# Moving the first weight differences of a gated feed-forward from VectorE to GpSimd, and a gate buffer with them, in a decoder-layer kernel

### What is the reference?

```python
y = jax.nn.sigmoid(ga) * (oa @ w_proj_a) + jax.nn.sigmoid(gb) * (ob @ w_proj_b)
x = x + y @ w_out

h2 = rmsnorm(x, norm2)
x = x + (jax.nn.silu(h2 @ w_ffn_gate) * (h2 @ w_ffn_up)) @ w_ffn_down   # D_FF = 2816
```

### What does the change do?

1. `t_first` goes: the eight differences of the first two pairs are made by GpSimd (`t_add`, which was there for the later pairs), in the order j = 2, 3, 5, 6 with p = 0 and 1 in turn, behind its last step of the second norm and before its first `y_mult`.
2. `gl` moves down by half a KB (164.5 to 164 KB from the base of the shared memory), and GpSimd's first two gate loads move from before the third barrier to behind it.
3. The loads of the next weight pair take the loop's own condition in the first pass too: `wr` of p = 0 is loaded again when the remainder of (0,6) is done, not when that of (0,4) and the difference for (0,6) are; that of p = 1 likewise.
4. On VectorE, `variance(1, 1, 7)` goes ahead of `s1_lo(5, 11)`, and the two large subtractions into `f21` and `s2f` go behind the products and `first_lo` that are shown. One wait of ScalarE is dropped.

```diff
--- before.py
+++ after.py
@@ -213,7 +213,7 @@
     xk = at(100 * KB, "xk", [P, NT, D])
     y_hi = [at((132 + 16 * xh) * KB, f"y_hi{xh}", [P, 4, HALF], F32R) for xh in range(2)]
     y_lo = [at((140 + 16 * xh) * KB, f"y_lo{xh}", [P, 4, HALF], F32R) for xh in range(2)]
-    gl = at(658 * KB // 4, "gl", [P, 2, 2, HALF])
+    gl = at(164 * KB, "gl", [P, 2, 2, HALF])
     wout = at(2 * NK * S + 9 * S + 2 * S // 4 + S + to_tail + 4 * S, "wout", [P, 4, 2, 1024], F32R)
     f12 = at(64 * KB, "f12", [P, 4, HALF])
     f11 = at(72 * KB, "f11", [P, 4, HALF])
@@ -548,21 +548,13 @@
             store_x2(tt)
 
         def ffn_io(i, first=False, last=False):
-            if first:
-                sp.wait_ge(wlo_done, wn(0, 4))
-                sp.wait_ge(t_done, t_num(0, 6))
-            elif not last:
+            if not last:
                 sp.wait_ge(wlo_done, wn(2 * i, 6))
-            if not last:
                 load_wr(i + 1, 0)
             if not first:
                 store_sums(i - 1)
-            if first:
-                sp.wait_ge(wlo_done, wn(1, 4))
-                sp.wait_ge(t_done, t_num(1, 6))
-            elif not last:
+            if not last:
                 sp.wait_ge(wlo_done, wn(2 * i + 1, 6))
-            if not last:
                 load_wr(i + 1, 1)
             sp.wait_ge(y_done, Y0 + i + 1)
             store_y(i, 0)
@@ -835,11 +827,10 @@
             src = gd[2 * i + f]
             pool.dma_start(gl[:, xh, :, :], src[:, :, HALF * xh:HALF * xh + HALF]).then_inc(gl_in[xh], 16)
         pool.wait_ge(kv_ready, 8 * H)
-        pool.wait_ge(stage_lo, 8)
+        leave_phase(pool)
+        enter_phase(pool, 3)
         load_gates(0, 0)
         load_gates(0, 1)
-        leave_phase(pool)
-        enter_phase(pool, 3)
         for tt in range(NT):
             pool.dma_start(xk[:, tt, :], x_t[:, tt, :]).then_inc(xk_in[tt // 4], 16)
         for w in range(2, 4 * NC_IT):
@@ -885,6 +876,20 @@
             pool.wait_ge(sum_pool, SP0 + 4 * i + 3)
             pool.tensor_tensor(sq[:, 2, :], a12, sq[:, 1, :], ALU.subtract).then_inc(sum_pool, 1)
 
+        pool.wait_ge(down_ready, J0 + 16)
+        for e in range(2):
+            pool.wait_ge(wr_in[e], 16)
+            t_add(e, e, 2)
+        for e in range(2):
+            pool.wait_ge(t_done, t_num(e, 2))
+            t_add(e, e, 3)
+        for e in range(2):
+            pool.wait_ge(wlo_done, wn(e, 2))
+            pool.wait_ge(t_done, t_num(e, 3))
+            t_add(e, e, 5)
+        for e in range(2):
+            pool.wait_ge(wlo_done, wn(e, 3))
+            t_add(e, e, 6)
         y_mult(0, 1)
         y_mult(0, 2)
         t_adds(2, 0, 1)
@@ -1323,7 +1328,6 @@
         act.wait_ge(down_ready, J0 + 16)
         first_hi(2)
         act.wait_ge(prod, done(0, 0))
-        act.wait_ge(ssq_done, 2 * NT)
         act.copy(p1b[:, 0, :], ab(True, 0)).then_inc(p1_done, 1)
         turned(6)
         s1_hi(6)
@@ -1907,24 +1911,6 @@
             else:
                 dve.tensor_tensor(t, ab(e == 0, 6), p1, ALU.add).then_inc(evac, 1)
 
-        def t_first(p, j):
-
-            b11, b12 = wr[:, p, 0:4, 0:P], wr[:, p, 0:4, P:2 * P]
-            b21, b22 = wr[:, p, 4:8, 0:P], wr[:, p, 4:8, P:2 * P]
-            t = {j_: tq[:, t_place(p, j_), :].rearrange("p (kt n) -> p kt n", n=P) for j_ in (2, 3, 5, 6)}
-            x, y = {2: (b12, b11), 3: (b22, t[2]), 5: (b22, b12), 6: (b21, t[3])}[j]
-            if j == 2:
-                dve.wait_ge(wr_in[p], 16)
-                dve.wait_ge(down_ready, J0 + 16)
-            if j == 3:
-                dve.wait_ge(t_done, t_num(p, 2))
-            if j == 5:
-                dve.wait_ge(t_done, t_num(p, 3))
-                dve.wait_ge(wlo_done, wn(p, 2))
-            if j == 6:
-                dve.wait_ge(wlo_done, wn(p, 3))
-            dve.tensor_tensor(t[j], x, y, ALU.subtract).then_inc(t_done, 1)
-
         for tt in range(NT):
             down_add(J0, 2 * tt)
             if tt:
@@ -1941,13 +1927,11 @@
             if tt == 7:
                 s1_sum(5)
                 s2_lo(4, 10)
+        variance(1, 1, 7)
         s1_lo(5, 11)
-        variance(1, 1, 7)
         first_lo(2)
         normed2(7)
         s2_lo(5, 12)
-        t_first(0, 2)
-        t_first(1, 2)
         s1_sum(6)
         first_lo(3)
         s1_lo(6, 13)
@@ -1957,28 +1941,21 @@
         s2_lo(7, 16)
         first_lo(4)
         first_lo(5)
-        t_first(0, 3)
-        t_first(1, 3)
         dve.wait_ge(prod, done(1, 1))
         dve.wait_ge(sig_done, G0 + 1)
         dve.tensor_tensor(yq(0), ab(False, 0), sg[:, 0, :], ALU.mult).then_inc(y_done, 1)
+        first_lo(6)
+        dve.tensor_tensor(f21[:, :, :], f11[:, :, :], f21[:, :, :], ALU.subtract).then_inc(sum_dve, 1)
+        first_out(0, 2)
         dve.wait_ge(sum_dve, 8)
         dve.wait_ge(ah_done, 16)
-        first_lo(6)
+        dve.tensor_tensor(s2f[:, :, :], f12[:, :, :], s2f[:, :, :], ALU.subtract).then_inc(sum_dve, 1)
         first_lo(7)
-        dve.wait_ge(al_done, 16)
-        dve.tensor_tensor(f21[:, :, :], f11[:, :, :], f21[:, :, :], ALU.subtract).then_inc(sum_dve, 1)
-        dve.tensor_tensor(s2f[:, :, :], f12[:, :, :], s2f[:, :, :], ALU.subtract).then_inc(sum_dve, 1)
-        first_out(0, 2)
         first_out(1, 2)
         a_lo(4, s2f, 16)
         first_lo(8)
         first_out(0, 3)
         first_lo(9)
-        t_first(0, 5)
-        t_first(1, 5)
-        t_first(0, 6)
-        t_first(1, 6)
         a_lo(5, f21, 18)
         first_out(1, 3)
         first_lo(10)
```

### What does the profiler show before the change?

The page is one execution under the profiler, slowest core; times in us unless marked ns, Lnnn a source line. Parts: engine busy times, 40 slices in busy tenths (PEclk is TensorE's granted clock), DMA queues, the critical chain, the costliest instruction groups (busy, mean ns, idle before and its releaser), DMA issues. The chain is left out here.

```text
span 1904.9 us, 26501 instructions
## 1 busy us (share of the span) xinstructions
PE 1817.5 (95%) x8612; PEld 1506.0 (79%) x8612; DVE 1131.0 (59%) x1960; ACT 722.2 (38%) x1446; POOL 553.1 (29%) x654
## 2 busy tenths in 40 slices
PE   5999999999999799999997999999999999999999
PEld 4888878878877687878785888877888888888887
DVE  6552752752753856657586554587556555665786
ACT  5342342343243325353536213354333333334443
POOL 2211221221322605242422000005556555620120
PEclk9999999999999999999999999999999999999999
DMA  5111222212211211111024423223232323178764
GB/s 150 45 56 59 67 66 68 66 55 68 67 56 56 67 40 38 46 33 55 17 83 140 168 79 111 88 89 120 96 107 91 120 96 107 69 246 316 265 208 174
DMA packets 155026, 187.98 MB, mean 99 GB/s; under 512 B 9168, under 2 KB 105712, under 8 KB 154432
## 3 DMA queue, kind: packets, MB, share of 16 engines
q1 hardware_dynamic: 142352, 150.30, 24.3%
q0 software_dynamic: 7984, 28.29, 4.5%
q10 hardware_dynamic: 4608, 8.39, 1.1%
HBM read 144.59 MB, written 42.35 MB: 98 GB/s over the span
## 5 line engine op out<-in xcount | busy, mean ns | idle before, releaser
L2135 PE MATMUL bank<-act_hi,w_hi 128*128 128x512 f32 x1080 | 434.4, 402 | 4.0 <-DVE act_lo L1769 3.6
L2137 PE MATMUL bank<-act_hi,w_lo 128*128 128x512 f32 x1080 | 423.0, 392 | 0.0
L2136 PE MATMUL bank<-act_lo,w_hi 128*128 128x512 f32 x1080 | 422.1, 391 | 0.0
L2135 PEld LDWEIGHTS bank<-act_hi,w_hi 128*128 128x128 f32 x1080 | 203.9, 189 | 46.0 <-DVE act_lo L1769 4.2
L2137 PEld LDWEIGHTS bank<-act_hi,w_lo 128*128 128x128 f32 x1080 | 203.6, 188 | 43.9
L2136 PEld LDWEIGHTS bank<-act_lo,w_hi 128*128 128x128 f32 x1080 | 204.2, 189 | 39.7
L2135 PE MATMUL bank<-ca,wq 128*128 128x512 f32 x528 | 206.2, 391 | 7.6 <-DVE wq L1880 5.3
L2137 PE MATMUL bank<-ca,wq 128*128 128x512 f32 x528 | 205.5, 389 | 0.0
L2136 PE MATMUL bank<-ca,wq 128*128 128x512 f32 x528 | 205.5, 389 | 0.0
L1452 DVE TENSOR_TENSOR w_lo<-w_raw,w_hi 128x1024 fp32r<-128x1024 f32 x80 | 99.3, 1245 | 66.6 <-ACT w_hi L938 63.5
L2135 PEld LDWEIGHTS bank<-ca,wq 128*128 128x128 f32 x528 | 99.1, 188 | 30.8 <-issue 4.7
(11 more groups left out here) (353 smaller groups left out, 3516.7 us busy)
## 6 DMA issues: line engine op xcount, KB each, us to landing
w_raw<-in_w_in SPq DMA_DIRECT2D x60, 512.0 KB, 3.8
rawd<-in_w_ffn_down SPq DMA_DIRECT2D x99, 256.0 KB, 4.9
rx<-y_scratch SPq DMA_DIRECT2D x77, 256.0 KB, 4.3
wr<-in_w_ffn_gate SPq DMA_DIRECT2D x11, 1024.0 KB, 5.4
wr<-in_w_ffn_up SPq DMA_DIRECT2D x11, 1024.0 KB, 5.4
y_scratch<-sq SPq DMA_DIRECT2D x11, 1024.0 KB, 4.3
y_scratch<-yq SPq DMA_DIRECT2D x33, 256.0 KB, 2.0
gate_scratch<-gbuf ACTq DMA_DIRECT2D x32, 256.0 KB, 2.1
```

Source lines behind the costliest of these rows:

```text
L2135: pe.matmul(ps, lhs_hi, rhs_hi, start=first, stop=False, skip_group_check=onto)
L2136: pe.matmul(ps, lhs_hi, rhs_lo, start=False, stop=False, skip_group_check=onto)
L2137: return pe.matmul(ps, lhs_lo, rhs_hi, start=False, stop=last, skip_group_check=onto)
```

### How fast was the old version?

| | before |
|---|---|
| median of 3 runs | 1905.13 us (1904.43 to 1906.43) |
| profiled execution: its own time, its span | 1906.43 us, 1904.9 us |
| TensorE busy, share of the span | 1817.5 us, 95% |
| VectorE busy | 1131.0 us, 59% |
| ScalarE busy | 722.2 us, 38% |
| GpSimd busy | 553.1 us, 29% |
| 1035 to 1050 us: TensorE busy, granted clock | 12.01 of 15 us, 0.77 |
| 1251 to 1282 us: TensorE, VectorE, GpSimd busy | 27.37, 26.90 and 1.09 of 31 us |
| 1282 to 1312 us: TensorE, VectorE, GpSimd busy | 26.71, 27.72 and 9.79 of 30 us |

### What did the forecast say?

TensorE was taken to bound the kernel, so only its waits counted: 4 (gates) - 2 (relief) + 2.5 (slowing beside GpSimd) + 1 (late weights) = +5.5 us, 1910.6 us, with an 8 in 10 range of 1906.0 to 1915.0.

### What happened to the run time?

The edit cost 0.83% of the run time.

The changed kernel takes 1920.58 us (median of 4 runs, 1919.56 to 1922.32), the kernel before 1904.78 us in the same comparison: a ratio of 1.0083, with a 95% interval of 1.0065 to 1.0100. It is slower by 15.8 us where +5.5 us was forecast, and lies above the range.

A forecast was written before the change was run, and what follows sets the result against it.

The forecast's parts named there:

- The sign: Whole kernel: slower by 5.5 us, with chances of 0.70 for slower, 0.22 for same and 0.08 for faster.
- gates that land late (+4 us): Third barrier: gate loads issued only behind it shift the merge, so TensorE stands still 3.3 us, then some 0.6 us more.
- weights that are fetched late (+1 us): Feed-forward's start: weights of (2,0), fetched only after the remainder of (0,6), cost +1 us.
- differences on GpSimd that slow VectorE (+0.5 us with the relief): Feed-forward's start: GpSimd's differences slow a nearly full VectorE, +2.5 us, against about -2 us from waits taken away.
- 4.7 us for the loads to land: Third barrier: gate loads issued behind it land 4.7 us later by the median, shifting the whole merge by about that.
- 1.4 us of slack: Third barrier: first merge ends at 1047.81, TensorE takes that bank again at 1049.18, which leaves 1.4 us.
- 0.6 us at the next bank: Bank after the first merge: TensorE waits some 0.6 us more, since the second merge follows the first on VectorE.
- the cover of the load: Before (2,0): three products (8 us) hide nearly no more than the 5.4 us landing with the split; +1 us.
- 2.5 of mutual slowing: Feed-forward's start: splits beside GpSimd took up to 1.77 us, not 0.69; +2.5 us, mostly before the product (0,2).
- 2 of relief: Feed-forward's start: VectorE, rid of eight differences, spares TensorE waits of 1.37 and 0.7 us; about -2 us.
- the waits of 1.37 and 0.69 us: Feed-forward's start: TensorE's wait right behind the four differences of j = 5 and 6, and the next, both to go.
- The other side of the prediction: Gates land in 2 us, inside the slack, and GpSimd hardly slows VectorE: about 1902 us; chance of faster 0.08.

### Why was the prediction wrong?

The sign was right, and each of the three costs that were forecast is there: gates that land late (+4 us), weights that are fetched late (+1 us), differences on GpSimd that slow VectorE (+0.5 us with the relief). Each was sized too small, and TensorE's clock was left out. Undone one after the other in the changed kernel, the late gates give 6.8 us (1920.58 to 1913.79 us), the late weights 6.7 us (to 1907.12 us), and 2.2 us are left over the kernel before (1904.89 us): the differences on GpSimd and VectorE's new order. The main cause of the 15.8 us is thus that the change lets two groups of loads, the gates and the next pair's weights, start later: together 13.5 us. By these medians the weights were missed by most.

**The gates: +4 us was predicted, 6.8 to 8.5 us measured.** Moved alone in the kernel before, the two gate loads behind the barrier cost 8.5 us (1913.42 against 1904.89 us); put back in the changed kernel, they give 6.8 us. `gl` moved by its half KB together with them in both. The prediction took 4.7 us for the loads to land, the median of all such loads, less 1.4 us of slack, and 0.6 us at the next bank. In the changed kernel's trace the wait is 8.19 us. The first load took 6.6 us from its issue until ScalarE went on (1.9 us more than assumed; these two loads had a median of 5.9 us in the kernel before, too). Then ScalarE loaded its table for 1.28 us, which the prediction did not see: before, this stood at 1039.57 us, ahead of the barrier, and was hidden; the load of the table now waits for the data, too. And TensorE came to the bank 1.5 us sooner (1047.70 instead of 1049.18 us). 3.3 + 1.9 + 1.3 + 1.5 = 8.0 us; at the next bank there was no wait. The step that failed is the size of the delay: a median over 16 loads was put in for one load behind a barrier, and the instructions between landing and use were not counted. ScalarE: Activation LUTs in the Trainium skill, under "What ACT_TABLE_LOAD costs", gives about 1283 ns for such a load, whichever set; the trace agrees (1.28 us).

The slack of 1.4 us was that of one execution. In the trace of the kernel before TensorE ran at the lower of its two levels (granted clock 0.50, 1.2 GHz) from 1038.0 to 1044.1 us, behind a wait of 3.61 us; in the changed kernel's, behind a wait of 3.64 us, only from 1038.5 to 1041.3 us, and its way from that wait to the bank took 10.3 instead of 11.2 us. In the three other traces with early gates the first merge ended 0.2 to 0.4 us before TensorE came to the bank, and one of these, the kernel before with only the differences moved to GpSimd, has the same code up to there.

**What was left out: TensorE's clock.** The prediction counted waits only. After the wait of 8.19 us the granted clock was 0.50 for 6.1 us, which cost about 2.8 us more; in the start of the feed-forward the mean clock was 0.92 instead of 1.00, and the same 222 matmuls were busy 4.5 us longer. Over the whole span TensorE's busy time grew by 6.7 of 16.2 us. The rows of the kernel before did show this: behind its wait of 3.61 us at the third barrier fourteen matmuls ran at 0.50. In the start of the feed-forward the 4.5 us are the most that the clock can have cost. The kernel before had a wait of 2.96 us there at a clock of 1.00; with the gates alone loaded late, that stage had the same code and the same wait, eight matmuls behind it ran at the lower level, and the stage still took 57.1 us, as later waits were shorter.

**The late weights: +1 us was predicted, 6.7 us measured by the medians and 5.0 us by the traces.** (In what follows (p, j) is the product j of the weight pair p.) With the early condition put back (gates early in both) the median fell from 1913.79 to 1907.12 us, and the stretch from the first product to the eviction of (2,2) from 64.4 to 59.4 us. The step that failed is the cover of the load. The prediction put the remainder of (0,6), which releases the load, right behind the product (1,4), so that three products (8 us) would cover 5.4 us of load and the split. In the changed kernel's trace VectorE ended it only at 1310.0 us, in the course of (1,5), since it had larger splits to do first; the products still to run ended at about 1314.5 us and covered 4.5 us. The load let ScalarE go on 5.3 us after its issue, and the two splits followed. TensorE waited 2.26 us, and its clock fell to 0.76 on average in the 7 us around that wait.

**The differences on GpSimd: +0.5 us was predicted (2.5 of mutual slowing less 2 of relief), 2.5 us measured.** Moved alone, they give 1907.42 against 1904.89 us (interval of the ratio 1.0003 to 1.0023, or 0.6 to 4.4 us). The mechanism was right on both sides: the waits of 1.37 and 0.69 us are gone, and beside GpSimd's differences VectorE's operations take about 1 us longer (in the changed kernel 1.74 instead of 0.69 us, 2.28 instead of 1.28 us). The place was another than forecast: the slowing fell on one operation that TensorE waits for, the last row of the second norm (`xn`), and the wait before (0,2), where the prediction put most of it, stayed at 2.95 us. With the differences moved alone, waits of 1.86 us for that row, of 1.41 us behind it and of 2.16 us before (0,4) stood in place of the two that went (at these points the kernel before waited 0.25, 0.42 and 0.94 us): TensorE's idle time rose from 6.93 to 8.66 us, and its busy time by 1.1 us. Rows of the changed kernel, and then one of the kernel before, show what VectorE does not lose beside GpSimd, and what GpSimd loses:

```profile
1290.12 3.27 POOL L848 TENSOR_TENSOR tq<-wr,tq 128x512 f32<-128x512 f32 x1 [0.63 <-DVE wq L1884]
...
1292.17 0.68 DVE L1901 TENSOR_TENSOR ps<-bank,p1b 128x512 f32<-128x512 f32 x1
...
1292.77 2.77 DVE L1952 TENSOR_TENSOR s2f<-f,s2f 128x2048 f32<-128x2048 f32 x1
```

```profile
1329.87 1.28 POOL L857 TENSOR_TENSOR tq<-wr 128x512 f32<-128x512 f32 x1 [4.01 <-DVE wq L1880]
```

The addition from a PSUM bank (`ps<-bank,p1b`) takes 0.68 us, as ever, in the middle of a difference on GpSimd of 3.27 us; the subtraction behind it, of two operands in SBUF, takes 2.77 us instead of the 2.28 us of the kernel before, and GpSimd's difference itself is longer than the 1.28 us of one in the kernel before, during which VectorE ran nothing. SBUF — State Buffer in the Trainium skill, under "Who interferes with whom", says that VectorE contends with a GpSimd instruction that reads SBUF when it has two SBUF inputs, and does not with at most one outside its two-port modes; both of VectorE's rows agree.

**The other side of the prediction,** gates that land in 2 us and a VectorE that GpSimd hardly slows (about 1902 us), failed in both conditions: 6.6 us to go on, and about 1 us more for each split and norm row beside GpSimd. The range, 1906.0 to 1915.0 us, was too narrow above: both late loads were priced too low, and no term stood for the clock.

### What carries over to other kernels?

A load that moves behind a barrier costs its whole way from issue to use, with the table load and the in-order work between, and not the median landing time of its line; look for what used to be hidden ahead of the barrier. Take a slack from more than one trace: the 1.4 us here were 0.2 to 0.4 us in three others. Price a new wait of TensorE with the slower matmuls that may follow it: here 2.8 us behind a wait of 8.19 us. A difference that moves to GpSimd slows VectorE's work on two SBUF operands beside it, and gains nothing where TensorE waits for that work. Before a reload is tied to a later step, read from the trace when that step really ends: here at 1310.0 us, in the course of (1,5), and not right behind (1,4).

### What did the runs show of the hardware beyond that?

The length of the last wait alone does not tell whether TensorE's clock falls. The same wait of 2.96 us, before (0,2), with the same code around it, was followed by a granted clock of 1.00 in the kernel before and by eight matmuls 0.43 us apart when the gates alone were loaded late. In the changed kernel shorter waits were followed by the lower level: one of 2.26 us before (2,0), after which eight matmuls starting at 1318.05 us ran 0.43 us apart, and one of 1.96 us, 10 us behind the wait of 3.42 us.

The two gate loads behind the barrier, 512 KB each and issued by GpSimd, took about 6.2 us until ScalarE went on even with nothing queued behind them on their queue, while the same kind of load has a median of 4.7 us over the span.
